# Gate and up products as three 256-column matmuls, their rows 192 bytes past the weights modulo 256

## Chip, core and metric

The kernel runs on one core of a Trainium2 chip. The metric is the device time of one execution in microseconds (us): 1508.79 us, the median of 3 runs (1508.03 to 1509.84).

The engines are named as in the profile: PE does matmuls and loads their stationary operand (PEld), DVE and ACT do elementwise work, POOL does little here, and SP issues nearly all loads from HBM.

## What is computed

Two transformer blocks follow each other on a sequence of 256 tokens of width 1024, all in float32. Six times the blocks go through the same feed-forward layer (FFN), with 2816 hidden columns:

```
h = h + 0.5 * (silu(n @ w_gate) * (n @ w_up)) @ w_down      # n = norm(h)
```

(In the second block the norm is shifted and scaled, and the 0.5 is multiplied by a gain.) Between the FFNs stand a convolution and linear-attention mixer, a gate with a projection, differential attention, and a spatial gating unit, each with projections of 1024 by 256 column chunks.

## The kernel before

**Three products for one.** PE gets every float32 matrix as two parts, a high part (rounded for PE's fast float32 form) and a low part (what the rounding left). A product is hi·hi + hi·lo + lo·hi. For weights, ACT makes the high part of a 1 MB chunk (`split` at line 536, a copy that rounds) and DVE the low part (`split` at line 993, a subtraction). The activations of an FFN lie in `xs`, as `xs_hi` and `xs_lo`, those of the other projections in `xs` or in `cs_hi`, `cs_lo`, and the product silu(gate)·up in `g_pair`, which holds high and low part too and lies over `cs` and `arena`.

**How one tile product is issued.** PE multiplies a stationary 128x128 weight tile by a moving operand of 128 rows (partitions) by some columns. Two forms occur:

- The joined form (`joined`, lines 1691 and 1692): the high weight tile meets the high and the low part of the activations in one matmul of 512 columns, and the low weight tile meets the high part in one of 256. The two halves of the PSUM bank then hold two sums that have to be added. It is used for all gate and up products behind the first chunk (`wide_joined`) and for the down product.
- The form of three (`mm3`, lines 1623 to 1625): three matmuls of 256 columns into the same 256 columns of PSUM: high tile by high part, high tile by low part, low tile by high part. It is used in the mixers and projections.

In both, one *group* is what one weight tile needs: k (of 8 row tiles) by nb (of 2 column tiles), 16 groups to a chunk of gate or up weights.

**The FFN.** It has 22 chunks of gate and up weights in turn (11 steps of a gate chunk and an up chunk), and 12 chunks of down weights. Weights go through a ring of three buffers (`raw`, `w_hi`, `w_lo`): SP loads chunk c into `raw` once DVE is done with chunk c-3 (line 383), ACT splits chunk c once PE is done with chunk c-3, and PE starts chunk c once DVE's low part of it is there. On the gate and up chunks, ACT copies the second half of each PSUM bank to SBUF (`gate_low` line 651, `up_low` line 661), and DVE adds it to the first half (`gate_sum` line 1086, `gu_mul` line 1091). ACT then takes the silu, DVE multiplies, and ACT and DVE split the product for the down matmuls. In the first four FFNs DVE also sums up the modulation of the second block from loads of 576 KB each (`ada`, line 1111). Four of the six FFNs (`DEFER`) start their first two chunks on rows that aren't normed yet (`wide_u`, 256 or 258 columns), and do the rest joined. So 122 of the 132 gate and up chunks are in the joined form.

**Where things lie.** A partition of SBUF is laid out by the order of the `sb(...)` calls. All tensors up to `xs` are whole multiples of 256 bytes apart, and each weight tile starts at a multiple of 512 bytes in its buffer. In what follows the *distance* is the address of a moving row minus that of the weight tile, modulo 256. Rows of `xs` are `XS_ROW = T + 16` floats, 1088 bytes, so the row of k = 0 is at distance 0, that of k = 1 at 64, then 128, 192, and from k = 4 on the same again. Rows of `cs` and of `g_pair` are 1024 bytes and all at distance 0. Where the weights are the moving operand (`token_major`, attention's `value`) it goes the other way round.

Of the kernel before, what the change touches and what calls it, by code (L numbers as in the profile page):

```python
# [88 lines left out]
UP_NO = [sum(STEPS - (m in DEFER) for m in range(n) if STAGES[m][0] == "ffn") for n in range(len(STAGES))]  # L89
GATE_NO = [(STEPS - 1) * f for f in FFN_NO]  # L90
# [38 lines left out]
XS_ROW = T + 16  # L129
# [4 lines left out]
def two_blocks(nc, a, out):  # L134

    with ExitStack() as ctx:
# [24 lines left out]
        ada_flat = sb("ada", [P, 4 * D])  # L161
# [5 lines left out]
        consts = sb("consts_sb", [P, 6, P])  # L167
        tri, low_mask, up_mask, ident, causal, pair_ones = (consts[:, i, :] for i in range(6))
        ones_d = sb("ones_d", [P, P])
        ones_c = sb("ones_c", [P, P])  # L170
# [24 lines left out]
        def carve(n, rows=P):  # L195
# [9 lines left out]
        w_glr = carve(KT * 16).rearrange("p (k n) -> p k n", k=KT)  # L205

# [34 lines left out]
        b_mix = ada_flat[0:2, 2 * D + KT * P:2 * D + 2 * KT * P]  # L241
# [34 lines left out]
        gate_copied, gate_summed, up_copied, up_summed = \  # L276
            (sem(s) for s in ("gate_copied", "gate_summed", "up_copied", "up_summed"))
# [67 lines left out]
        def sides(a):  # L345

            at = GATE_UP_AT[a % 3]
            return banks8[:, at:at + 2, 0:T], banks8[:, at:at + 2, T:2 * T]
# [123 lines left out]
        def _(pool):  # L472
# [14 lines left out]
            pool.dma_start(consts[:, :, :], a["consts"]).then_inc(consts_in, 16)  # L487
# [39 lines left out]
        def _(act):  # L527
# [113 lines left out]
            def ffn(n):  # L641
# [6 lines left out]
                def gate_low(s):  # L648
# [4 lines left out]
                def silu_of_sum(s):  # L653
                    act.wait_ge(gate_summed, GATE_NO[n] + s)
                    act.activation(silu_g[:, :], silu_g[:, :], ACT.Silu).then_inc(silu_done, 1)

                def up_low(s):
# [1616 lines left out]
```

## Time and profile before

| | us |
|---|---|
| median of 3 runs | 1508.79 |
| the profiled execution | 1507.29 |
| its span in the trace | 1505.5 |
| PE busy | 1473.1 |
| DVE busy | 1177.2 |
| ACT busy | 820.0 |

PE is busy in 98% of the span. Matmuls overlap in the pipeline, so the mean duration of one (some 280 ns for 256 columns) isn't what it costs. What it costs is the time from its start to the start of the next. The rows below give these starts, either as a first and a last start with a count, or one by one.

### The profile page before, as it was taken

The numbers are of one execution on the slowest core, as the hardware profiler recorded it, in microseconds if no ns is written. First come the engines' busy times: TensorE is split into PE (matmuls) and PEld (weight loads), VectorE is DVE, ScalarE is ACT, GpSimd is POOL, SyncE is SP. The second block draws the span as 40 slices with busy tenths as digits, with TensorE's granted clock in tenths as the row PEclk, the third lists the DMA queues.
The fourth block names the chain that finished last, engine by engine and source line by source line (L and its number), as shares of the span: only waits on it lengthen the run. The fifth ranks groups of instructions, "written<-read, shape, count | busy, mean of one in ns | idle before, by whom it ended". The sixth has DMA issues, their size and how long they took to land.

```text
span 1505.5 us, 22326 instructions
## 1 busy us (share of the span) xinstructions
PE 1473.1 (98%) x9258; PEld 1314.9 (87%) x9258; DVE 1177.2 (78%) x1394; ACT 820.0 (54%) x998; POOL 49.6 (3%) x40
## 2 busy tenths in 40 slices
PE   7999999899999999999999899999999999999998
PEld 6888889898888998888888888889888889988887
DVE  6988889689889778889767798898866566786654
ACT  6655354575553575554577665555655445565442
POOL 1000015200000000000000000000000000000000
PEclk9999999999999999999999999999999999999999
DMA  8988955279889559889534398897655555465551
GB/s 287 310 295 287 339 194 167 84 250 313 297 284 330 178 191 303 296 289 311 168 113 142 128 304 294 288 325 253 191 188 182 184 166 169 141 221 180 186 184 68
DMA packets 275972, 341.69 MB, mean 227 GB/s; under 512 B 6931, under 2 KB 256939, under 8 KB 275872
## 3 DMA queue, kind: packets, MB, share of 16 engines
q1 hardware_dynamic: 273904, 334.74, 67.3%
q0 software_dynamic: 1968, 5.54, 1.1%
q8 instruction: 73, 1.20, 0.3%
q14 instruction: 27, 0.22, 0.0%
HBM read 339.18 MB, written 2.63 MB: 227 GB/s over the span
## 4 chain that ended last, share of the span: by engine, by line
PE 86%; DVE 7%; ACT 4%; issue 1%; DMA 1%; DVEq 0%; SPq 0%; ACTq 0%
PE banks L1691 43%; PE banks L1692 22%; PE banks L1623 5%; PE banks L1624 5%; PE banks L1625 5%; DVE w_lo L993 1%; ACT w_hi L536 1%; DVE xn L1064 1%; DVE ada_acc L1111 1%; ACT xs L566 1%; DVE x_res L1137 1%; PE banks L1763 1%; ACT xn L555 1%; DVE xs L1012 1%; DMA ada<-in_ada_w 0%
## 5 line engine op out<-in xcount | busy, mean ns | idle before, releaser
L1691 PE MATMUL banks<-xs,w_hi 128*128 128x512 f32 x1952 | 682.7, 393 | 3.2 <-DVE w_lo L993 3.0
L993 DVE TENSOR_TENSOR w_lo<-raw,w_hi 128x2048 fp32r<-128x2048 f32 (+1 forms) x241 | 537.9, 2237 | 161.5 <-ACT w_hi L536 161.3
L536 ACT ACTIVATE w_hi<-raw 128x2048 fp32r<-128x2048 f32 (+1 forms) x249 | 464.8, 1870 | 214.9 <-PE banks L1692 169.7
L1692 PE MATMUL banks<-xs,w_lo 128*128 128x256 f32 x1952 | 547.6, 281 | 0.0
L1691 PEld LDWEIGHTS banks<-xs,w_hi 128*128 128x128 f32 x1952 | 366.4, 188 | 88.4 <-DVE w_lo L993 4.3
L1691 PE MATMUL banks<-g_pair,w_hi 128*128 128x512 f32 x1056 | 366.9, 391 | 0.0
L1692 PEld LDWEIGHTS banks<-xs,w_lo 128*128 128x128 f32 x1952 | 366.8, 188 | 0.0
L1692 PE MATMUL banks<-g_pair,w_lo 128*128 128x256 f32 x1056 | 295.7, 280 | 0.0
L1691 PEld LDWEIGHTS banks<-g_pair,w_hi 128*128 128x128 f32 x1056 | 197.5, 187 | 43.2
L1692 PEld LDWEIGHTS banks<-g_pair,w_lo 128*128 128x128 f32 x1056 | 199.6, 189 | 0.0
L1111 DVE SCALAR_TENSOR_TENSOR ada_acc<-ada,c_act,ada_acc 128x1152 f32<-128x1152 f32 x124 | 175.2, 1413 | 12.3 <-DMA ada<-in_ada_w 9.7
L661 ACT ACTIVATE gu<-banks 128x512 f32<-128x512 f32 x62 | 37.1, 599 | 142.1 <-PE banks L1692 142.1
L651 ACT ACTIVATE silu_g<-banks 128x512 f32<-128x512 f32 x60 | 35.9, 598 | 134.6 <-PE banks L1692 134.6
L1623 PE MATMUL banks<-xs,w_hi 128*128 128x256 f32 x352 | 101.9, 289 | 1.0 <-DVE xs L1012 1.0
L1624 PE MATMUL banks<-xs,w_hi 128*128 128x256 f32 x352 | 98.7, 280 | 0.0
L1625 PE MATMUL banks<-xs,w_lo 128*128 128x256 f32 x352 | 98.7, 280 | 0.0
L1623 PEld LDWEIGHTS banks<-xs,w_hi 128*128 128x128 f32 x352 | 66.3, 188 | 4.2 <-issue 3.9
L1091 DVE TENSOR_TENSOR gu<-banks,gu 128x512 f32<-128x512 f32 x62 | 42.8, 691 | 31.3 <-ACT gu L661 31.3
L1624 PEld LDWEIGHTS banks<-xs,w_hi 128*128 128x128 f32 x352 | 66.2, 188 | 1.0 <-issue 1.0
L1625 PEld LDWEIGHTS banks<-xs,w_lo 128*128 128x128 f32 x352 | 66.4, 189 | 0.0
L1623 PE MATMUL banks<-cs_hi,w_hi 128*128 128x256 f32 x176 | 52.2, 296 | 9.4 <-DVE cs_lo L1011 7.2
L1086 DVE TENSOR_TENSOR silu_g<-banks,silu_g 128x512 f32<-128x512 f32 x60 | 41.2, 687 | 19.1 <-ACT silu_g L651 19.1
(302 smaller groups left out, 1694.9 us busy)
## 6 DMA issues: line engine op xcount, KB each, us to landing
ada<-in_ada_w SPq DMA_DIRECT2D x128, 576.0 KB, 6.9
raw<-in_ffn_wg SPq DMA_DIRECT2D x44, 1024.0 KB, 5.5
raw<-in_ffn_wu SPq DMA_DIRECT2D x44, 1024.0 KB, 5.5
raw<-in_ffn_w_in SPq DMA_DIRECT2D x43, 1024.0 KB, 7.1
raw<-in_ffn_wd SPq DMA_DIRECT2D x32, 1024.0 KB, 5.2
raw<-in_ffn_w_out SPq DMA_DIRECT2D x16, 1024.0 KB, 6.4
raw<-in_ffn_wd SPq DMA_DIRECT2D x16, 768.0 KB, 4.9
raw<-in_attn_w_qkv SPq DMA_DIRECT2D x12, 1024.0 KB, 5.3
```

The source lines that it names most:

```text
L536: act.activation(w_hi[:, s, 0:width(c)], raw[:, s, 0:width(c)], ACT.Copy).then_inc(hi_ready, 1)
L651: act.activation(two(silu_g), sides(2 * s)[1], ACT.Copy).then_inc(gate_copied, 1)
L661: act.activation(two(gu), sides(2 * s + 1)[1], ACT.Copy).then_inc(up_copied, 1)
L993: dve.tensor_tensor(w_lo[:, s, 0:width(c)], raw[:, s, 0:width(c)], w_hi[:, s, 0:width(c)].bitcast(F32), ALU.subtract).then_inc(lo_ready, 1)
L1086: dve.tensor_tensor(two(silu_g), sides(2 * s)[0], two(silu_g), ALU.add).then_inc(gate_summed, 1)
L1091: dve.tensor_tensor(two(gu), sides(2 * s + 1)[0], two(gu), ALU.add).then_inc(up_summed, 1)
L1111: ins = dve.scalar_tensor_tensor(out=ada_acc[:, :], in0=w, scalar=by, in1=ada_acc[:, :], op0=ALU.mult, op1=ALU.add)
L1623: pe.matmul(out_, a_hi, b_hi, start=start, stop=False, skip_group_check=True)
L1624: pe.matmul(out_, a_hi, b_lo, start=False, stop=False, skip_group_check=True)
L1625: return pe.matmul(out_, a_lo, b_hi, start=False, stop=stop, skip_group_check=True)
L1691: pe.matmul(o, wh[:, k, m], pair, start=first, stop=False, skip_group_check=True)
L1692: return pe.matmul(o[:, 0:T], wl[:, k, m], pair[:, 0, :], start=False, stop=last, skip_group_check=True)
```

## The change

Gate and up products take the form of three in place of the joined one (`wide_tiles` for `wide_joined`). Their sum is then whole in 256 columns of each PSUM bank, so ACT takes the silu from PSUM in one step (`gate_silu`) and DVE multiplies from PSUM in one step (`gu_mul`), and the two copies on ACT and the two sums on DVE of each step go. The down product stays joined.

The tensors are laid out anew. `ones_d` and `ones_c` (512 bytes each) now lie ahead of `g_pair`, so `g_pair` is still at distance 0. A pad of 48 floats (192 bytes) ahead of `cs` puts `cs`, and behind it `arena`, `xs` and `p_hi`, `p_lo`, at distance 192. Rows of `xs` are 1280 bytes, five times 256, so every k is at 192. Where weights are the moving operand, the distance is 64. To make room, three of six constant tiles move into `arena` (`masks`, a second small load on POOL's queue), `ada` shrinks, and `b_mix` moves. The filler matmuls of line 1771 read 384 columns for 512.

```
-XS_ROW = T + 16
+XS_ROW = T + 64
+CS_LEAD = 48
...
-        xs = sb("xs", [P, 2, KT, XS_ROW], F32R)
-        xs_hi, xs_lo = xs[:, 0, :, 0:T], xs[:, 1, :, 0:T]
-        p_hi = sb("p_hi", [P, 2, T], F32R)
-        p_lo = sb("p_lo", [P, 2, T], F32R)
+        ones_d = sb("ones_d", [P, P])
+        ones_c = sb("ones_c", [P, P])
         with nc.sbuf_tensor("g_pair", [P, 2, 2 * STEPS, T], F32R) as g_pair:
             pass
+        sb("cs_lead", [P, CS_LEAD])
         cs_hi = sb("cs_hi", [P, KT, T], F32R)
         cs_lo = sb("cs_lo", [P, KT, T], F32R)
...
         arena = sb("arena", [P, ARENA])
+        xs = sb("xs", [P, 2, KT, XS_ROW], F32R)
+        xs_hi, xs_lo = xs[:, 0, :, 0:T], xs[:, 1, :, 0:T]
+        p_hi = sb("p_hi", [P, 2, T], F32R)
+        p_lo = sb("p_lo", [P, 2, T], F32R)
...
-            pool.dma_start(consts[:, :, :], a["consts"]).then_inc(consts_in, 16)
+            pool.dma_start(consts[:, :, :], a["consts"][:, 3:6, :]).then_inc(consts_in, 16)
+            pool.dma_start(masks, a["consts"][:, 0:3, :]).then_inc(consts_in, 16)
...
-                    act.activation(two(silu_g), sides(2 * s)[1], ACT.Copy).then_inc(gate_copied, 1)
...
+                    act.activation(two(silu_g), tiles_of(2 * s), ACT.Silu).then_inc(silu_done, 1)
...
-                    dve.tensor_tensor(two(gu), sides(2 * s + 1)[0], two(gu), ALU.add).then_inc(up_summed, 1)
-                    dve.wait_ge(up_summed, done)
+                    dve.wait_ge(chunks_done, c0 + 2 * s + 2)
+                    if s0 + s:
+                        dve.wait_ge(gulo_ready, s0 + s)
                     dve.wait_ge(silu_done, s0 + s + 1)
-                    dve.tensor_tensor(gu[:, :], gu[:, :], silu_g[:, :], ALU.mult).then_inc(gu_ready, 1)
+                    dve.tensor_tensor(two(gu), tiles_of(2 * s + 1), two(silu_g), ALU.mult).then_inc(gu_ready, 1)
...
-                    ins = joined(banks8[:, at + nb, :], s, k, nb, xs[:, :, k, 0:T], k == 0, k == KT - 1)
+                    m = slice(nb * P, (nb + 1) * P)
+                    ins = mm3(banks8[:, at + nb, 0:T], wh[:, k, m], wl[:, k, m], xs_hi[:, k, :], xs_lo[:, k, :],
+                              k == 0, k == KT - 1)
```

On DVE, one step (a gate chunk and an up chunk) of the first FFN's loop is this before; `w_lo` is the split, `ada_acc` the modulation:

```order
L1086 TENSOR_TENSOR silu_g<-banks,silu_g 128x512 [waits gate_copied]
L993 TENSOR_TENSOR w_lo<-raw,w_hi 128x2048 [waits hi_ready]
L1111 SCALAR_TENSOR_TENSOR ada_acc<-ada,c_act,ada_acc 128x1152 [waits ada_step,ada_in1]
L1091 TENSOR_TENSOR gu<-banks,gu 128x512 [waits up_copied]
L1094 TENSOR_TENSOR gu<-gu,silu_g 128x512 [waits silu_done,up_summed]
L993 TENSOR_TENSOR w_lo<-raw,w_hi 128x2048 [waits hi_ready]
L1111 SCALAR_TENSOR_TENSOR ada_acc<-ada,c_act,ada_acc 128x1152 [waits ada_step,ada_in2]
L1011 TENSOR_TENSOR g_pair<-gu,g_pair 128x512 [waits guhi_ready]
```

and this after:

```order
L981 TENSOR_TENSOR w_lo<-raw,w_hi 128x2048 [waits hi_ready]
L1094 SCALAR_TENSOR_TENSOR ada_acc<-ada,c_act,ada_acc 128x1152 [waits ada_step,ada_in0]
L1077 TENSOR_TENSOR gu<-banks,silu_g 128x512 [waits silu_done,gulo_ready,chunks_done]
L981 TENSOR_TENSOR w_lo<-raw,w_hi 128x2048 [waits hi_ready]
L1094 SCALAR_TENSOR_TENSOR ada_acc<-ada,c_act,ada_acc 128x1152 [waits ada_step,ada_in1]
L999 TENSOR_TENSOR g_pair<-gu,g_pair 128x512 [waits guhi_ready]
```

The two sums are gone, and the multiplication waits for PE's chunk itself (`chunks_done`) in the place where the sum of up waited for ACT's copy of it.

On ACT, the same step is this before; `w_hi` is the split, `gate_low` and `up_low` are the two rows that read `banks`:

```order
L651 ACTIVATE silu_g<-banks 128x512 [waits gu_ready,chunks_done]
L536 ACTIVATE w_hi<-raw 128x2048 [waits chunks_done,raw_in2]
L655 ACTIVATE silu_g<-silu_g 128x512 [waits gate_summed]
L661 ACTIVATE gu<-banks 128x512 [waits gulo_ready,chunks_done]
L536 ACTIVATE w_hi<-raw 128x2048 [waits chunks_done,raw_in0]
L665 ACTIVATE g_pair<-gu 128x512 [waits gu_ready]
```

and, with the first row of the next step, this after:

```order
L657 ACTIVATE g_pair<-gu 128x512 [waits gu_ready]
L653 ACTIVATE silu_g<-banks 128x512 [waits gu_ready,chunks_done]
L538 ACTIVATE w_hi<-raw 128x2048 [waits chunks_done,raw_in0]
L538 ACTIVATE w_hi<-raw 128x2048 [waits chunks_done,raw_in1]
L657 ACTIVATE g_pair<-gu 128x512 [waits gu_ready]
```

The silu stands where the copy of the gate stood, ahead of the split, and no row of ACT waits for a sum of DVE any more.

## Rows read from the trace of the kernel before

**Rows 1.** The page: busy us (share of span) xcount; chain that ended last.
```profile
PE 1473.1 (98%) x9258; PEld 1314.9 (87%) x9258; DVE 1177.2 (78%) x1394; ACT 820.0 (54%) x998; POOL 49.6 (3%) x40
...
PE 86%; DVE 7%; ACT 4%; issue 1%; DMA 1%; DVEq 0%; SPq 0%; ACTq 0%
```
**Rows 2.** Waits, PE's own: who was waited for, us in total, times, longest.
```profile
PE banks L1623 <- DVE cs_lo L1011: 7.2, 2, 5.0
...
PE banks L1691 <- DVE w_lo L993: 3.0, 4, 1.2
```
**Rows 3.** Groups by line: xcount, busy us, mean ns, idle before and its releaser.
```profile
L1691 PE MATMUL banks<-xs,w_hi 128*128 128x512 f32 x1952 | 682.7, 393 | 3.2 <-DVE w_lo L993 3.0
...
L1623 PE MATMUL banks<-xs,w_hi 128*128 128x256 f32 x352 | 101.9, 289 | 1.0 <-DVE xs L1012 1.0
...
L1623 PE MATMUL banks<-cs_hi,w_hi 128*128 128x256 f32 x176 | 52.2, 296 | 9.4 <-DVE cs_lo L1011 7.2
```
**Rows 4.** One line's matmuls in a stretch, xcount, first and last start: gate and up, joined.
```profile
L1691 PE MATMUL banks<-xs,w_hi x288: 387/393/397, 559.8 to 660.0; 128*128 128x512 f32 x144
```
**Rows 5.** The same of a down product (joined, distance 0).
```profile
L1691 PE MATMUL banks<-g_pair,w_hi x121: 391/391/391, 667.3 to 708.9; 128*128 128x512 f32 x121
```
**Rows 6.** The same of the form of three on `xs` in the mixer.
```profile
L1624 PE MATMUL banks<-xs,w_hi x75: 274/282/283, 211.6 to 237.8; 128*128 128x256 f32 x75
```
**Rows 7.** Timeline, mixer's output projection (`cs`, distance 0): start us, us, engine, line.
```profile
299.85 0.28 PE L1623 MATMUL banks<-cs_hi,w_hi 128*128 128x256 f32 x1
...
306.33 0.28 PE L1623 MATMUL banks<-cs_hi,w_hi 128*128 128x256 f32 x1
```
**Rows 8.** Timeline, attention's first q chunk, from its start and at its end.
```profile
728.14 0.36 PE L1623 MATMUL banks<-xs,w_hi 128*128 128x256 f32 x1 [0.97 <-DVE xs L1012]
...
733.33 0.28 PE L1623 MATMUL banks<-xs,w_hi 128*128 128x256 f32 x1
...
733.68 0.28 PE L1623 MATMUL banks<-xs,w_hi 128*128 128x256 f32 x1
...
734.36 0.28 PE L1623 MATMUL banks<-xs,w_hi 128*128 128x256 f32 x1
```
**Rows 9.** Timeline, attention, k = 7 of its third chunk, and the next chunk's first.
```profile
740.15 0.28 PE L1623 MATMUL banks<-xs,w_hi 128*128 128x256 f32 x1
...
740.38 0.28 PE L1625 MATMUL banks<-xs,w_lo 128*128 128x256 f32 x1
...
740.84 0.28 PE L1623 MATMUL banks<-xs,w_hi 128*128 128x256 f32 x1
```
**Rows 10.** Waits of SP's queue: the loads of weights.
```profile
SPq L383 <- DVE w_lo L993: 1094.6, 231, 19.8
```
**Rows 11.** Windows: stretch, busy us (xcount) by engine, granted clock, DMA share, GB/s.
```profile
470.00:488.00 18.00, 18.00 (x106) 15.87 (x105) 16.04 (x18) 6.78 (x6) 0.00 (x0) 1.00 0.97 346
575.00:675.00 100.00, 100.00 (x575) 87.79 (x574) 86.87 (x70) 51.09 (x51) 0.00 (x0) 1.00 0.88 293
```
**Rows 12.** Windows that hold the mixer's and attention's waits.
```profile
250.00:300.00 50.00, 45.05 (x358) 42.19 (x357) 37.29 (x85) 28.79 (x47) 14.20 (x4) 0.97 0.33 106
...
800.00:850.00 50.00, 44.86 (x350) 40.77 (x349) 33.44 (x66) 34.58 (x70) 0.00 (x0) 1.00 0.30 96
```
**Rows 13.** Groups by line: the copies on ACT and the sums on DVE.
```profile
L661 ACT ACTIVATE gu<-banks 128x512 f32<-128x512 f32 x62 | 37.1, 599 | 142.1 <-PE banks L1692 142.1
L651 ACT ACTIVATE silu_g<-banks 128x512 f32<-128x512 f32 x60 | 35.9, 598 | 134.6 <-PE banks L1692 134.6
...
L1091 DVE TENSOR_TENSOR gu<-banks,gu 128x512 f32<-128x512 f32 x62 | 42.8, 691 | 31.3 <-ACT gu L661 31.3
...
L1086 DVE TENSOR_TENSOR silu_g<-banks,silu_g 128x512 f32<-128x512 f32 x60 | 41.2, 687 | 19.1 <-ACT silu_g L651 19.1
```
**Rows 14.** Groups by line and form: weights moving, and the deferred chunks of 258 columns.
```profile
L1623 PE MATMUL banks<-w_hi,xs 128*128 128x256 f32 x160 | 46.6, 291 | 1.0 <-DVE xs L1012 1.0
...
L1661 PE MATMUL banks<-xs,w_hi 128*128 128x258 f32 x96 | 25.8, 290 | 0.0
```

More of the change, by code:

```diff
@@ L88 @@
 AFTER_NO = [sum(AFTER_FFN[:n]) for n in range(len(STAGES))]
-UP_NO = [sum(STEPS - (m in DEFER) for m in range(n) if STAGES[m][0] == "ffn") for n in range(len(STAGES))]
-GATE_NO = [(STEPS - 1) * f for f in FFN_NO]
 def rows_of(a):
@@ L166, in two_blocks @@
         cols = sb("cols_sb", [P, NCOLS])
[L167 to L170, printed above, removed]
+        consts = sb("consts_sb", [P, 3, P])
+        ident, causal, pair_ones = (consts[:, i, :] for i in range(3))
         ones_v = sb("ones_v", [P, P])
@@ L205, in two_blocks @@
         w_glr = carve(KT * 16).rearrange("p (k n) -> p k n", k=KT)
+        masks = carve(3 * P).rearrange("p (i n) -> p i n", i=3)
+        tri, low_mask, up_mask = (masks[:, i, :] for i in range(3))
         top[0] = 0
@@ L240, in two_blocks @@
         w_mix = ada_flat[:, 2 * D:2 * D + KT * P].rearrange("p (g t) -> p g t", g=KT)
-        b_mix = ada_flat[0:2, 2 * D + KT * P:2 * D + 2 * KT * P]
+        top[0] = KEPT
+        b_mix = carve(KT * P, 2)
         top[0] = 0
@@ L343, in conv_acc, with tiles_of @@
             return bank[4 + k // 2][:, k % 2 * T:(k % 2 + 1) * T]
-        def sides(a):
+        def tiles_of(a):
             at = GATE_UP_AT[a % 3]
-            return banks8[:, at:at + 2, 0:T], banks8[:, at:at + 2, T:2 * T]
+            return banks8[:, at:at + 2, 0:T]
         def two(t):
@@ L646, in ffn, with gate_silu @@
                     act.wait_ge(cols_in, 16)
-                def gate_low(s):
+                def gate_silu(s):
                     act.wait_ge(chunks_done, c0 + 2 * s + 1)
                     act.wait_ge(gu_ready, s0 + s)
-                    act.activation(two(silu_g), sides(2 * s)[1], ACT.Copy).then_inc(gate_copied, 1)
[L653 to L657, printed above, removed]
-                    act.wait_ge(chunks_done, c0 + 2 * s + 2)
-                    if s0 + s:
-                        act.wait_ge(gulo_ready, s0 + s)
-                    act.activation(two(gu), sides(2 * s + 1)[1], ACT.Copy).then_inc(up_copied, 1)
+                    act.activation(two(silu_g), tiles_of(2 * s), ACT.Silu).then_inc(silu_done, 1)
                 def gu_high(s):
@@ L676, in ffn @@
                     act.wait_ge(chunks_done, c0 + 1)
-                    act.activation(two(silu_g), sides(0)[0], ACT.Silu).then_inc(silu_done, 1)
+                    act.activation(two(silu_g), tiles_of(0), ACT.Silu).then_inc(silu_done, 1)
                     if n == 0:
@@ L693, in ffn @@
                     if a % 2:
-                        gate_low(a // 2)
-                    elif a > 2 or not d:
-                        up_low(a // 2 - 1)
+                        gate_silu(a // 2)
                     split(c0 + a + 2)
-                    if a % 2:
-                        silu_of_sum(a // 2)
-                    else:
+                    if a % 2 == 0:
                         gu_high(a // 2 - 1)
@@ L1387, in mix @@
                 conv(6)
-                dve.wait_ge(consts_in, 16)
+                dve.wait_ge(consts_in, 32)
                 chosen(0)
@@ L1692, in joined, with wide_tiles @@
                 return pe.matmul(o[:, 0:T], wl[:, k, m], pair[:, 0, :], start=False, stop=last, skip_group_check=True)
-            def wide_joined(s, at, n, each, halves=False):
+            def wide_tiles(s, at, n, each, halves=False):
+                wh, wl = lin(s, w_hi), lin(s, w_lo)
                 order = [(k, nb) for k in range(KT) for nb in range(2)] if each or halves else \
@@ L1732, in norm @@
                 if n and not after:
[L1733 removed]
+                    pe.wait_ge(consts_in, 32)
                 if JOINT[n]:
@@ L1770, in norm @@
                     for _ in range(FILL):
-                        pe.matmul(bank[MISC][:, :], ones_d[:, :], consts[:, 0:4, :], start=True, stop=True,
+                        pe.matmul(bank[MISC][:, 0:3 * P], ones_d[:, :], consts[:, :, :], start=True, stop=True,
                                   skip_group_check=True)
```

19 lines of the change are left out of this document (5 added, 14 removed).

## The prediction

> **What bounds the kernel now.** I read the page first. PE is busy for 1473.1 of 1505.5 us, and the chain that ended last is 86% PE [rows 1]. So PE sets the time, and the other engines count only where PE waits for them. It hardly does: its longest wait in total is 7.2 us in the mixers, and on the gate and up chunks it waits 3.0 us in four pieces, as many as there are FFNs that start deferred [rows 2]. The granted clock is at its full 2.4 GHz in the stretches that I use [rows 11]. Busy time alone doesn't say how fast PE goes, since matmuls overlap. So next I took the starts of one line's matmuls.
>
> In the joined form on `xs`, 288 groups start between 559.8 and 660.0 us, 287 steps in 100.2 us: **349.1 ns a group** [rows 4]. The down product, the same two matmuls, takes 41.6 us for 120: **346.7 ns** [rows 5]. The first sees its rows at distances 0, 64, 128 and 192 in turn, the second always at 0. The form of three on `xs` in the mixer takes 26.2 us for 74 groups: **354 ns**, or 118 a matmul [rows 6]. The form of three on `cs`, always at distance 0, takes 6.48 us for 18 groups (the loop has one row of line 1623 to a group): 360 ns, **120 a matmul** [rows 7].
>
> At the distances that it has now, the form of three is thus slower than the joined one, by 5 ns a group on `xs`. Whether the change gains depends on one number that no long stretch of the trace shows: the step at a constant distance of 192.
>
> There are short stretches of it. In attention's q and k chunks the two column tiles of one k follow each other, so six matmuls in a row have one distance. The chunk that starts at 728.14 has 48 matmuls and its last six, from 733.68 to the next chunk's first at 734.36, are k = 7, at 192. They take 0.68 us: **113.3 ns each**. The three ahead of them (k = 6, distance 128) take 0.35 us, 116.7 each [rows 8]. In the third chunk k = 7 begins at 740.15 with steps of some 0.12, and from its third matmul on four steps take 0.46 us, 115 each by these rounded starts [rows 9]. So at 192 the step falls to about 113 and stays there, and at 0 it stays at 120. I take 113.3 for a long stretch at 192, since the longest undisturbed piece gives it; its bounds are 113 and, if the stretch drifts back, 120.
>
> A rule of the Trainium skill speaks against this. It says ("TensorE: Matmul & The Clock Gate", Step-by-step: what each phase is for) that loading the next tile's weights takes no SBUF bandwidth from the running matmul, as PE reads the two through independent ports; then no address would matter. Its gap of N/2.4 + 2.5 ns (same page, Back-to-back issue gap) gives, as an estimate, 327.5 ns for three matmuls of 256 and 325.0 for the joined pair, so the change would cost 2.5 x 1952 = 4.9 us. The trace disagrees: the same form takes 120 ns at one distance and 113.3 at another.
>
> **The change part by part.**
>
> Gate and up products. There are 1952 joined groups [rows 3], and each goes from 349.1 to 3 x 113.3 = 340 ns: 9.1 x 1952 = **17.8 us less**. All of it lies on PE's path while PE doesn't wait. In the four deferred FFNs the chunk ahead of PE's wait for `w_lo` [rows 2] gains nothing, since DVE's work sets the end there, nor does the first FFN's second chunk: 5 chunks of 16 groups by 9.1 ns, 0.7 us given back.
>
> The form of three elsewhere goes to 192 too. On `xs` there are 352 groups [rows 3], from 354 to 340: 14 x 352 = 4.9 us. On `cs` there are 176 [rows 3], from 360 to 340: 20 x 176 = 3.5 us. Not all of that counts. In the mixer and in attention PE stands idle for some 5 us out of 50 [rows 12], so there other engines set part of the pace. By the code, 112 of the `xs` groups are the mixer's, whose waits come behind them, and I give them nothing (1.6 us). Attention has 128 on `xs` and 64 on `cs`, worth 1.8 + 1.3 = 3.1 us between many waits, and I count half. So 8.4 - 1.6 - 1.5 = **5.3 us less**, with 0 and 8.4 as ends.
>
> What I count at nothing: matmuls with the weights moving (160 groups [rows 14], now mixed, then at 64) and the deferred chunks' first two (128 groups by the code, 96 of them of 258 columns [rows 14]). Bounds for both are the steps at 113.3 and 120 against 118 now, -14 to +6 ns a group: -4.0 to +1.7 us over 288 groups. They are nearest to what they are now. The remaining small forms (128 groups on lines 1644, 1661 and 1680 and on `p`) stand mostly behind waits for single tiles.
>
> Work taken off ACT and DVE. ACT's copies are 37.1 + 35.9 us, DVE's sums 42.8 + 41.2 us [rows 13], in all 73 and 84 us. PE waits 3.0 us in the whole run for DVE's weights on these chunks, so this is off the path and brings nothing. It gives room: in a step of two chunks, 11.17 us now and 10.88 then, DVE works 9.7 us now (86.87 in 100 us [rows 11]) and 1.4 less then. So neither turns into the bound. What is added is `gu_mul`'s wait for the chunk on DVE, in the place of a wait for ACT's copy of the same chunk; behind it is queued the next split, which needs the same chunk done (its buffer of `w_hi` is freed by it). The silu on ACT stands ahead of a split that waits for the same gate chunk. So both waits end when the next row's would have ended anyhow.
>
> Loads. PE asks for a chunk every 5.44 us in place of 5.59, so the 293 GB/s of a stretch with modulation loads [rows 11] become 293 x 349.1/340 = 301. In another stretch the same queue moves 346 GB/s at a share of 0.97 [rows 11], and the queue's waits are for DVE to free a buffer, 1094.6 us [rows 10], not for data. Hidden. POOL's extra load of 192 KB comes with the first loads of all and is needed by PE only after its first chunk; nothing. The filler matmuls end inside waits; nothing.
>
> The sum: 17.8 - 0.7 + 5.3 = 22.4 us. The profiled execution took 1507.3, so 1484.9, and as the median of the runs stands 1.5 above it, **1486 us**.
>
> **The rivals.**
>
> *The rate doesn't follow the distance.* The 113 could belong to the change from one distance to the next (attention's rows come from 128 to 192) and not to 192 itself. Then a long stretch takes what the form of three takes elsewhere, 118 to 120. At 118, gate and up go to 354: +4.9 x 1952 = 9.6 us and nothing else moves, **1518 us**. At 120, it is 360, +21.3 us, and **1530** or a little over. It decides from 349.1/3 = 116.4 ns on. For it: nothing shows more than six matmuls at 192. Against it: at 0 the stretch of 54 holds 120 exactly, so a constant distance does settle at a rate, and the six at 192 show no drift from 113.3. Slower, 0.10. The Trainium skill's rule above belongs beside this one, as by it the distance means nothing.
>
> *It settles between.* A stretch at 192 alternates between 113 and 120 and averages 116 to 117. Gate and up gain nothing, the others some 3 us: **1505**. 0.05.
>
> *DMA becomes the bound* in the first four FFNs, 82 of the 122 chunks, if 293 GB/s is near what loads of these shapes allow. Then 82 x 16 x 9.1 = 11.9 us of the gain stay in waits for `raw`: **1498**. Against it the 346 GB/s. 0.08.
>
> *Everything counts*: all of 8.4 us and the -4.0 us too. 17.8 - 0.7 + 8.4 + 4.0 = 29.5 us, **1479**. This is the near edge of the forecast and not a case apart.
>
> **How the numbers follow.** The forecast (1478 to 1493) has 0.77. The ranking is by how directly rows show each: the step at 192 is read, the waits are few, the DMA margin is read. With the DMA case, 1477 to 1499 holds 0.85, which leaves the middle and slow cases out. What a measurement of this kernel can tell from no change is about 0.2%, 3 us. Faster by over that: 0.77 + 0.08 and 0.03 of the middle case, 0.88. Within it: the other 0.02. Slower: 0.10.
>
> **What would show it.** In the profile after, a long stretch of line 1605 (the first of three) in a gate and up stage should show 340 ns from start to start, 50 us should hold 147 groups where it held 143, and the down product should still show 346.7. The projections on `cs` should show 113 in place of 120. PE's busy share should stay at 97 to 98%, with its waits for `w_lo` not above 5 us. I am wrong if a gate and up group takes over 345 ns, or if it takes 340 and PE waits for `w_lo` in the first four FFNs (then it is loads), or if the mixers give all of their gain back.

## The result, and the profile after

The changed kernel takes **1494.92 us**, the median of seven runs (1490.24 to 1506.12), against 1508.79 us before. The ratio is 0.9925 with a 95% interval of 0.9901 to 0.9949. It is faster, by 13.9 us between the medians (some 11 us by the ratio), where the sum of the prediction gave 22.4. Its runs also lie further apart, 15.9 us from lowest to highest, where seven runs of the kernel before, beside them, lie within 4.2 us. The profiled execution took 1504.42 us (span 1502.6), near the slow end, so it must be read against 1484.9, the sum for a profiled execution.

The page of the changed kernel: busy us (share of span) xcount, and the chain that ended last.

```profile
PE 1468.5 (98%) x11210; PEld 1392.9 (93%) x11210; DVE 1094.0 (73%) x1272; ACT 757.1 (50%) x876; POOL 50.2 (3%) x41
...
PE 89%; ACT 5%; DVE 5%; issue 1%; DMA 0%; SPq 0%; DVEq 0%; ACTq 0%
```

Against [rows 1], DVE is lighter by 83 us, about what its removed sums took (84), and ACT by 63, some 10 less than the rows of its copies add up to (73). PE still sets the time. PE's own waits are what they were in [rows 2]:

```profile
PE banks L1605 <- DVE cs_lo L999: 7.4, 3, 5.0
...
PE banks L1605 <- DVE w_lo L981: 3.5, 3, 1.4
```

So the missing time isn't in waits. It is in the steps. These are line 1605's matmuls (the first of three) in long stretches of the gate and up chunks, one for each FFN in order: duration min/median/max in ns, first and last start.

```profile
L1605 PE MATMUL banks<-xs,w_hi x207: 276/276/276, 59.8 to 129.8; 128*128 128x256 f32 x104
...
L1605 PE MATMUL banks<-xs,w_hi x213: 281/281/281, 359.9 to 434.9; 128*128 128x256 f32 x107
...
L1605 PE MATMUL banks<-xs,w_hi x250: 276/276/276, 569.8 to 654.4; 128*128 128x256 f32 x125
...
L1605 PE MATMUL banks<-xs,w_hi x199: 281/281/281, 899.9 to 969.9; 128*128 128x256 f32 x199
...
L1605 PE MATMUL banks<-xs,w_hi x199: 281/281/281, 1090.0 to 1160.0; 128*128 128x256 f32 x199
...
L1605 PE MATMUL banks<-xs,w_hi x227: 281/281/281, 1350.1 to 1429.9; 128*128 128x256 f32 x114
```

The first FFN makes 206 steps in 70.0 us, **340 ns** a group, and so does the third (249 in 84.6). The other four take **353 to 354 ns** (198 steps in 70.0 us in the fourth and fifth). There is nothing between, and each FFN keeps its value from its fourth chunk, or an earlier one, to its last. The median duration marks the two: 276 ns in the quick rhythm, 281 in the slow one. A chunk of 16 groups is 5.44 us in the one and 5.65 in the other, where it was 5.59 before.

The windows of a quick and of a slow stretch: us, then busy us (xcount) of PE, PEld, DVE, ACT and POOL, granted clock, DMA share, GB/s.

```profile
60.00:160.00 100.00, 100.00 (x811) 97.16 (x810) 79.17 (x60) 44.62 (x37) 0.00 (x0) 1.00 0.91 302
...
900.00:1000.00 100.00, 100.00 (x777) 96.53 (x777) 76.73 (x58) 44.55 (x41) 0.00 (x0) 1.00 0.88 293
```

The granted clock is the same, PE is never idle in either, and the loads move 302 and 293 GB/s. Both windows run on into the down product.

The down product, joined and at distance 0, has two rhythms too. The same view of line 1673, for the fourth FFN, the fifth and the sixth:

```profile
L1673 PE MATMUL banks<-g_pair,w_hi x64: 395/398/403, 989.7 to 1011.9; 128*128 128x512 f32 x64
...
L1673 PE MATMUL banks<-g_pair,w_hi x108: 391/391/391, 1184.7 to 1221.8; 128*128 128x512 f32 x108
...
L1673 PE MATMUL banks<-g_pair,w_hi x115: 395/398/403, 1449.7 to 1490.0; 128*128 128x512 f32 x115
```

The fifth shows the 346.7 ns of [rows 5] (107 steps in 37.1 us), the fourth and the sixth 352 to 354 ns (114 steps in 40.3 us). The first three are quick, but in the second and the third some thirty groups at the end, behind a wait of PE, are slow. The projections on `cs` do what was expected. These are the first and the last of thirty starts of line 1605 in the mixer's output projection:

```profile
295.98 0.28 PE L1605 MATMUL banks<-cs_hi,w_hi 128*128 128x256 f32 x1
...
305.83 0.28 PE L1605 MATMUL banks<-cs_hi,w_hi 128*128 128x256 f32 x1
```

29 steps in 9.85 us are 340 ns, where [rows 7] had 360.

### The profile page after: what moved, and what is told of

It is laid out like the page before. It is cut to its first block, busy times and chain, and to the rows that moved or that the text cites. A ratio compares the mean times of both kernels' runs of the same rounds, so it can differ in the third digit from the quotient of the medians.

```text
span 1502.6 us, 25924 instructions
## 1 busy us (share of the span) xinstructions
PE 1468.5 (98%) x11210; PEld 1392.9 (93%) x11210; DVE 1094.0 (73%) x1272; ACT 757.1 (50%) x876; POOL 50.2 (3%) x41
## 4 chain that ended last, share of the span: by engine, by line
PE 89%; ACT 5%; DVE 5%; issue 1%; DMA 0%; SPq 0%; DVEq 0%; ACTq 0%
PE banks L1605 20%; PE banks L1606 19%; PE banks L1607 19%; PE banks L1673 16%; PE banks L1674 8%; ACT w_hi L538 1%; DVE xn L1052 1%; DVE w_lo L981 1%; ACT xs L568 1%; ACT xn L557 1%; PE banks L1748 1%; DVE xs L1000 1%; PE banks L2047 0%; ACT L587 0%; PE banks L1662 0%
## 5 line engine op out<-in xcount | busy, mean ns | idle before, releaser
L1605 PE MATMUL banks<-xs,w_hi 128*128 128x256 f32 x2304 | 646.4, 281 | 5.0 <-DVE w_lo L981 3.5
L1606 PE MATMUL banks<-xs,w_hi 128*128 128x256 f32 x2304 | 642.5, 279 | 0.0
L1605 PEld LDWEIGHTS banks<-xs,w_hi 128*128 128x128 f32 x2304 | 435.3, 189 | 9.5 <-issue 4.7
L1606 PEld LDWEIGHTS banks<-xs,w_hi 128*128 128x128 f32 x2304 | 432.7, 188 | 1.0 <-issue 1.0
L1094 DVE SCALAR_TENSOR_TENSOR ada_acc<-ada,c_act,ada_acc 128x1152 f32<-128x1152 f32 x124 | 175.2, 1413 | 12.3 <-DMA ada<-in_ada_w 10.5
L1077 DVE TENSOR_TENSOR gu<-banks,silu_g 128x512 f32<-128x512 f32 x62 | 42.5, 685 | 16.7 <-PE banks L1607 16.7
L1606 PE MATMUL banks<-cs_lo,w_hi 128*128 128x256 f32 x176 | 50.5, 287 | 0.0
L1607 PE MATMUL banks<-cs_hi,w_lo 128*128 128x256 f32 x176 | 50.5, 287 | 0.0
L1605 PE MATMUL banks<-w_hi,xs 128*128 128x256 f32 x160 | 46.2, 289 | 1.4 <-DVE xs L1000 1.4
L1605 PEld LDWEIGHTS banks<-cs_hi,w_hi 128*128 128x128 f32 x176 | 35.0, 199 | 11.7 <-issue 8.5
L1315 DVE SCALAR_TENSOR_TENSOR banks<-arena,cols_sb,banks 128x226 f32<-128x226 f32 (+29 forms) x120 | 45.7, 461 | 0.0
L999 DVE TENSOR_TENSOR g_pair<-gu,g_pair 128x512 fp32r<-128x512 f32 x66 | 45.1, 684 | 0.0
```

Of the source, the lines that this page charges most:

```text
L999: return dve.tensor_tensor(out_lo, t, hi.bitcast(F32), ALU.subtract)
L1077: dve.tensor_tensor(two(gu), tiles_of(2 * s + 1), two(silu_g), ALU.mult).then_inc(gu_ready, 1)
L1094: ins = dve.scalar_tensor_tensor(out=ada_acc[:, :], in0=w, scalar=by, in1=ada_acc[:, :], op0=ALU.mult, op1=ALU.add)
L1315: ins = dve.scalar_tensor_tensor(out=acc if back else conv_y[:, k, :], in0=glu[:, k, 0:T - back], scalar=col("conv_w", k * CONV + step), i ...
L1605: pe.matmul(out_, a_hi, b_hi, start=start, stop=False, skip_group_check=True)
L1606: pe.matmul(out_, a_hi, b_lo, start=False, stop=False, skip_group_check=True)
```

## The experiments

Two theories were put against each other after this profile. **Phase**: at one distance PE's stream of matmuls has two rhythms that hold themselves, and how the stream starts after PE's last stall picks one. **Surroundings**: the slow FFNs have something that slows them, such as the deferred start, the loads, or what ACT and DVE do beside PE. All four slow FFNs of the profile above were deferred ones, which speaks for the second. Besides, the parts of the change were to be told apart: the form, the distance, and the relief of ACT and DVE.

**The changed kernel once more.**

> The changed kernel once more, for a second profile. Its first profile showed gate and up chunks of 5.44 us (340 ns a group) in the first and third FFN, and of 5.65 us (353 ns) in the four FFNs that start deferred. Theory A: at distance 192 PE's stream has two stable rhythms, 340 and 353 ns a group, and which one an FFN gets depends on the phase in which PE comes out of its last stall; then some of the four deferred FFNs show 5.44 this time, and the time of a run differs by about 4 us for each FFN that changes (20 chunks of 0.21 us). Theory B: something in the deferred FFNs themselves (the 258-column matmuls ahead of them, the loads or the engines' work there) keeps them slow; then all four show 5.65 again and the first and third 5.44.

1496.18 us (1495.99 to 1500.24), ratio 0.9922 (0.9907 to 0.9937). The gate and up stretches of the second FFN (deferred) and the third (not deferred):

```profile
L1605 PE MATMUL banks<-xs,w_hi x213: 276/276/276, 360.0 to 432.0; 128*128 128x256 f32 x107
...
L1605 PE MATMUL banks<-xs,w_hi x246: 281/281/281, 569.9 to 656.5; 128*128 128x256 f32 x123
```

They have changed places: 212 steps in 72.0 us are 340 ns, 245 in 86.6 us 353. In this execution the third, fourth and sixth FFN were slow. The same program does other things to the same FFN, so the deferred start is not the cause.

The two traces also show where the choice falls. These are the third and the fourth chunk of the second FFN, in the first profile and then in this one:

```profile
L1605 PE MATMUL banks<-xs,w_hi x16: 276/276/276, 321.1 to 326.2; 128*128 128x256 f32 x16
L1605 PE MATMUL banks<-xs,w_hi x15: 281/281/384, 327.7 to 332.7; 128*128 128x256 f32 x15
...
L1605 PE MATMUL banks<-xs,w_hi x16: 276/276/276, 322.3 to 327.4; 128*128 128x256 f32 x16
L1605 PE MATMUL banks<-xs,w_hi x15: 276/276/384, 328.9 to 333.8; 128*128 128x256 f32 x15
```

In both executions the third chunk is quick. Then PE waits for DVE's `w_lo`, and a step takes 1.5 us. Behind that wait the first execution goes on slow (281) and the second quick (276). In the five profiles with this gate and up code, no stretch of gate and up changes its rhythm at any other place than such a wait.

**The form alone**, at the distances of before.

```
-XS_ROW = T + 64
+XS_ROW = T + 16
...
-        sb("cs_lead", [P, CS_LEAD])
```

> The form of three for gate and up, but rows of xs as before (272 floats, distances 0, 64, 128, 192 in turn) and cs and p at distance 0. Both theories: about 118 ns a matmul as in the mixer before, 354 ns a group for 349.1, so 4.9 x 1952 = 9.6 us slower than the kernel before (1518 us, ratio 1.006), down at 346.7. If the gain came from the form or from the work taken off ACT and DVE and not from the distance, it would be faster than before.

1518.96 us, ratio 1.0068 (1.0053 to 1.0083).

```profile
L1604 PE MATMUL banks<-xs,w_hi x278: 278/280/282, 569.9 to 668.2; 128*128 128x256 f32 x139
```

277 steps in 98.3 us, 355 ns a group. This kernel has all of the relief on ACT and DVE and is slower than before. The 5.8 ns a group by 1952 groups are 11.3 us, and the gate and up stages of the six FFNs are 11.3 us longer in this trace than in that of before. So the relief is worth nothing here, and the form brings a gain only with the distance.

**The layout alone**: the joined form, the new distances.

```
-XS_ROW = T + 16
+XS_ROW = T + 64
+CS_LEAD = 48
...
+        sb("cs_lead", [P, CS_LEAD])
```

> The joined form for gate and up as before, but the new layout (xs, cs and p at distance 192, g_pair at 0). The projections gain what they gain in the changed kernel, 3 to 8 us. Theory 1: a weight load costs the stream 16 cycles less of 2.4 GHz (6.7 ns) at 192 than at 0 in the joined form too; then a group of gate and up takes about 333 to 340 ns and the kernel is 20 to 30 us faster than before, faster than the changed one. Theory 2: the joined form gains nothing from 192; a group stays at 347 to 350 and the kernel is 3 to 8 us faster.

1517.55 us, ratio 1.0061 (1.0044 to 1.0078): both expectations missed. Gate and up, then the down product:

```profile
L1697 PE MATMUL banks<-xs,w_hi x255: 397/397/398, 570.0 to 659.7; 128*128 128x512 f32 x128
...
L1697 PE MATMUL banks<-g_pair,w_hi x72: 395/398/403, 679.8 to 704.9; 128*128 128x512 f32 x72
```

Gate and up take 353 ns (254 steps in 89.7 us). So 192 is no better address for all forms: it suits the form of three and is bad for the joined one. And the down product, with nothing changed in it, now takes the slow rhythm. That costs 1952 x 4 + 1056 x 6.6 ns = 14.8 us, less what the projections gain (8.9 us are left between the medians).

**The step by distance, measured apart.** Behind the changed kernel's end, 160 trials run while all else is idle: 36 matmuls in the form of three (six trials for each of 16 distances) or 12 joined groups (four trials each), on one weight tile after another. Each trial waits for a copy on DVE, which has seventeen lengths in turn. The kernel's time holds the trials and isn't compared.

```
+TRIALS = [(4 * d, pair) for pair, count in ((0, 6), (1, 4)) for r in range(count) for d in range(16)]
...
+                        ins = mm3(bank[0][:, 0:T], tile_at(2 * i), tile_at(2 * i + 1), rows_at(0, o), rows_at(1, o),
+                                  i == 0, i == 11)
...
```

> The changed kernel with 160 short trials behind its end, when all other engines and loads are idle. Each trial is a stretch of 36 matmuls of 256 columns in the form of three (96 trials) or of 12 joined groups (64 trials), with one constant distance of 0 to 240 bytes in steps of 16, behind a wait of PE for DVE. Theory A (two rhythms by the phase out of a stall): at 192 some of six trials settle at 113.3 ns a matmul and others at 117.7, and at 0 all settle at 120. Theory B (the slow rhythm comes from the surroundings in the deferred FFNs): at 192 all six settle at 113.3. The program is longer by about 600 us; its time says nothing else.

Settled values, in ns: for the form of three the mean of the last nine steps, for a joined group that of the last six.

| distance | form of three, one matmul | joined, one group |
|---|---|---|
| 0 | 120.0 (five of six) | 346.7 three times, 353.3 once |
| 32 | 116.6 to 117.8 | 346.7 |
| 64 | 117.8 | 349 to 353 |
| 96 | 119.6 to 120.4 | 350.0 |
| **112** | **113.3, all six** | 353.3 |
| 128 | 118.6 to 119.1 | 351 |
| 160 | 117.1 to 118.6 | **346.7, all four** |
| **192** | **113.3 five times, 117.8 once** | 353.3 |
| 224 | 118.1 to 118.8 | 353.3 |

At the seven distances left out, the form of three took 116.6 to 119.8, except one trial of six at 16, which took 113.3, and a joined group 346.7 to 360.0. The sixth trial at 0 was the first of all: most of its steps took 213 ns, at a granted clock of 0.52, which is the level of 1.2 GHz.

Two trials at 192, a quick one and a slow one. Of each stand two starts of the first of three matmuls, with nine matmuls from the one to the other:

```profile
1636.49 0.28 PE L1612 MATMUL banks<-w_lo,w_hi 128*128 128x256 f32 x1
...
1637.51 0.28 PE L1612 MATMUL banks<-w_lo,w_hi 128*128 128x256 f32 x1
...
1714.92 0.28 PE L1612 MATMUL banks<-w_lo,w_hi 128*128 128x256 f32 x1
...
1715.98 0.28 PE L1612 MATMUL banks<-w_lo,w_hi 128*128 128x256 f32 x1
```

Nine matmuls take 1.02 us (113.3 each) in the one and 1.06 us (117.8) in the other, with the same operands and nothing else running. So the two rhythms belong to PE's stream itself, and loads and elementwise work are not needed for them. At 112 only the quick one was seen. The first steps of a trial are uneven: at 192 it took up to five of them until the step held at 113.3, at 0 up to ten until it held at 120.0.

**More trials around 112 and 192**, the same code with another list.

```
+TRIALS = [(o, 0) for r in range(12) for o in (28, 48, 26, 27, 29, 30)] + [(o, 1) for r in range(8) for o in (0, 8, 36, 40)]
```

> The trials behind the end once more: form of three, twelve trials each at distances 104, 108, 112, 116, 120 and 192, and joined, eight trials each at 0, 32, 144 and 160. If 112 has one rhythm alone, all twelve settle at 113.3 there, and of twelve at 192 some two settle at 117.8. Joined at 0: most at 346.7 and some at 353.3 (one of four before); at 32, 144 and 160 all at 346.7. Rival: 112 was chance, and some of twelve settle slower.

At 112 all twelve trials took 113.3 to 113.4. At 192 seven took 113.3 and five 117.8, where some two slow ones had been expected. Four bytes beside 112 the gain is gone: 120.0 at 108, 121.7 to 122.2 at 116. Joined groups at 0 took 346.7 four times and 353.3 four times; at 32, 144 and 160 they took 346.7 every time.

**The pad at 28 floats for 48**, meant to put `xs` and `cs` at 112.

```
-CS_LEAD = 48
+CS_LEAD = 28
```

> The changed kernel with the pad ahead of cs at 28 floats in place of 48, so xs, cs and p lie at distance 112; nothing else. In the trials behind the end, all six at 112 settled at 113.3 ns a matmul, where one of six at 192 settled at 117.8. If the rhythm alone is what the changed kernel lacks, all six FFNs show chunks of 5.44 us in the profile, in every run, and the time is the forecast of the prediction: 1486 us (1482 to 1489), ratio 0.983 to 0.987, with runs within 0.3% of each other. Rival: 112 too has a slow rhythm that six trials missed, or long stretches beside the other engines' work drift; then some FFNs show 5.65 or more, and it stays at 1492 to 1500 as the changed kernel.

1525.52 us, ratio 1.0103 (1.0086 to 1.012). The edit did not do what it was meant to: the pad of 112 bytes was laid out as 128, so the rows lay at 128.

```profile
L1605 PE MATMUL banks<-xs,w_hi x281: 279/281/285, 569.8 to 669.5; 128*128 128x256 f32 x141
```

280 steps in 99.7 us are 356 ns, or 118.7 a matmul, which is the table's value at 128. So the kernel follows the table, if not as planned.

**The down product in the form of three, with that pad ahead of `g_pair`**, met the same mishap:

```
+        sb("cs_lead", [P, CS_LEAD])
...
-        sb("cs_lead", [P, CS_LEAD])
...
+        wh, wl, m = lin(slot(a), w_hi), lin(slot(a), w_lo), slice(nb * P, (nb + 1) * P)
+        ins = mm3(banks8[:, DOWN_AT[pair] + nb, 0:T], wh[:, r, m], wl[:, r, m], g_pair[:, 0, k, :],
...
```

> As lead_112, and the down product in the form of three too, with the pad ahead of g_pair, so that g_pair lies at 112 as well; DVE adds one sum to the residual in place of two. A group of down goes from 346.7 to 340 ns: 6.7 ns by 1056 groups is 7.1 us less than lead_112, 1479 us (1475 to 1482), and a little more where DVE's adds at the end of an FFN stand on the path. Rival: the gain is eaten by the waits at the end of the FFNs, where DVE and ACT set the pace: then 1483 to 1486.

1527.41 us, ratio 1.0118 (1.0103 to 1.0133), with 356 ns in the down product as well. All it tells is that 128 is bad for that product too.

**A small matmul ahead of each chunk**, of 16 to 128 columns in turn, into a part of the bank that nobody reads.

```
+                if size and not (each or halves):
+                    pe.matmul(banks8[:, at, T:T + size], wh[:, 0, 0:P], xs_hi[:, 0, 0:size], start=True, stop=True,
...
```

> The changed kernel (distance 192) with one more matmul ahead of each gate and up chunk but the first of an FFN, of 16 to 128 columns (16 more with each chunk, by eight), into the unused half of a PSUM bank. It shifts the phase of the stream and changes nothing else. Theory A (the phase decides and holds): within one FFN the rhythm changes from chunk to chunk, and chunks of 340 ns a group stand beside chunks of 353. Theory B (something in the FFN decides): all chunks of one FFN have the same rhythm, as without the added matmuls. 119 added matmuls of 30 to 120 ns cost 4 to 14 us.

1515.17 us, one run. From the sixth chunk on, the same chunks are quick and slow in all six FFNs: chunks 6 to 13 take 5.77, 5.58, 5.73, 5.76, 5.77, 5.57, 5.77 and 5.77 us from start to start, each with some 0.1 us for what was added. Before, a whole FFN kept one rhythm. So what is done to the stream sets the rhythm, and the FFN's place in the kernel doesn't. In the first FFN the matmul of 48 columns stands ahead of the third chunk. The second and the third chunk:

```profile
L1605 PE MATMUL banks<-xs,w_hi x14: 276/276/277, 22.3 to 26.7; 128*128 128x256 f32 x14
...
L1605 PE MATMUL banks<-xs,w_hi x15: 281/281/282, 27.5 to 32.5; 128*128 128x256 f32 x15
```

Here the 48 columns lead from the quick rhythm into the slow one, and so they do in the third FFN. Ahead of the 11th and the 19th chunk of all six FFNs they lead from the slow one into the quick one. So they turn the rhythm over, 14 times of 14.

**One such matmul for each FFN**, of 48 columns, ahead of its fifth chunk.

```
+                    wide_tiles(slot(a), GATE_UP_AT[a % 3], n, False, c0 + a == 1, 48 if a == 4 else 0)
```

> The changed kernel (distance 192) with one added matmul of 48 columns ahead of the fifth gate and up chunk of each FFN, into the unused half of a PSUM bank: six added matmuls in all. In the run with one ahead of each chunk, 48 columns led into the fast rhythm every time, whatever the rhythm before. If the phase decides and holds, chunks from the fifth on show 5.44 us in all six FFNs, down groups 346.7 ns, and the time is what the changed kernel would take without its slow stretches: 1504.4 less 80 chunks by 0.21 us and some 2 us of down, plus 6 x 0.12 us: 1486 us (1483 to 1489), runs within 0.3%. Rival: the rhythm doesn't hold over a whole FFN without more kicks, or other engines throw it back; then some FFNs show 5.65 and it stays at 1490 to 1500.

1511.04 us (1509.43 to 1514.78, eleven runs), ratio 1.0019 (1.001 to 1.0028): slower by 16 us than without those six matmuls. The timeline of PE around the first of them:

```profile
37.80 0.28 PE L1605 MATMUL banks<-xs,w_hi 128*128 128x256 f32 x1
...
38.14 0.28 PE L1605 MATMUL banks<-xs,w_hi 128*128 128x256 f32 x1
...
38.48 0.18 PE L1680 MATMUL banks<-xs,w_hi 128*128 128x48 f32 x1
38.51 0.36 PE L1605 MATMUL banks<-xs,w_hi 128*128 128x256 f32 x1
...
38.95 0.28 PE L1605 MATMUL banks<-xs,w_hi 128*128 128x256 f32 x1
...
39.30 0.28 PE L1605 MATMUL banks<-xs,w_hi 128*128 128x256 f32 x1
...
39.65 0.28 PE L1605 MATMUL banks<-xs,w_hi 128*128 128x256 f32 x1
```

and the same line's stretches on both sides:

```profile
L1605 PE MATMUL banks<-xs,w_hi x32: 276/276/277, 27.6 to 38.1; 128*128 128x256 f32 x32
...
L1605 PE MATMUL banks<-xs,w_hi x173: 281/281/282, 38.9 to 99.7; 128*128 128x256 f32 x173
```

31 steps in 10.5 us are 339 ns ahead of it, 172 in 60.8 us are 353 behind it. The profile shows this in all six FFNs, which all came in quick, and the slow rhythm then holds to the last up chunk. This missed what was expected. The expectation had misread the run before: 48 columns lead into the quick rhythm only from the slow one, and here each FFN was quick ahead of them. For the phase theory it is the plainest sign: one matmul of some 0.1 us decides the rhythm of the eighteen chunks behind it. 6 x 18 x 0.21 = 23 us on top of a kernel that is quick throughout (1488, below) is 1511.

**`xs` and `cs` truly at 112**, by views that begin inside a larger tensor.

```
+SHIFT = 28
+XS_SHIFT = 60
...
+        cs_flat = sb("cs", [P, SHIFT + 2 * KT * T], F32R)
...
+        xs = sb("xs", [P, 2, KT, XS_ROW], F32R)[:, :, :, XS_SHIFT:XS_SHIFT + T + 2]
```

> The changed kernel with xs and cs at a true distance of 112 (shifted within their tensors; in lead_112 the pad was rounded up to a multiple of 32 bytes, so that its operands lay at 128, whose trials took 118.8 ns a matmul and whose gate and up chunks took 5.70 us). In 18 trials of 18 at 112 the matmul settled at 113.3 to 113.4 ns. So all six FFNs should show 5.44 us in every run: 1485 us (1482 to 1488), ratio 0.982 to 0.986, and runs within 0.3%. Rival: long stretches beside the other engines' work don't hold it; then 1490 or more.

1493.27 us (1492.67 to 1493.67), ratio 0.9896 (0.9881 to 0.9911). Gate and up, then down:

```profile
L1606 PE MATMUL banks<-xs,w_hi x241: 275/275/275, 569.9 to 651.5; 128*128 128x256 f32 x121
...
L1674 PE MATMUL banks<-g_pair,w_hi x74: 395/398/403, 675.9 to 701.7; 128*128 128x512 f32 x74
```

Gate and up take 340 ns in all six FFNs, and the runs lie within 1.0 us again. But the down product, at distance 0, took the slow rhythm in all six (73 steps in 25.8 us, 353 ns): 1056 x 6.6 ns = 7.0 us of the 8 by which the expected 1485 was missed.

**With `g_pair` at 160**, where the joined trials had one value. Against the kernel before it, `SHIFT` grows so that `cs` stays at 112.

```
-SHIFT = 28
+SHIFT = 52
+LEAD = 40
...
+        sb("lead", [P, LEAD])
```

> As at_112 (gate and up in the form of three at distance 112, the down product joined), with g_pair moved from distance 0 to 160. In at_112 all gate and up chunks took 5.44 us, but all down chunks went into the joined form's slow rhythm, 353 ns a group in place of 346.7. In the trials the joined form took 346.7 at 160 in 12 trials of 12, and at 0 either. If the rhythm at 0 is all that at_112 lacks, down chunks show 5.55 us in all six FFNs and the time is 6.6 x 1056 = 7 us less than at_112, the forecast of the prediction: 1486 us (1484 to 1489). Rival: the down product's rhythm is set by something else than its distance (the form ahead of it, the engines' work at the end of the FFN); then 1493 again.

1488.28 us (1486.52 to 1489.06), ratio 0.9863 (0.9847 to 0.988).

```profile
L1608 PE MATMUL banks<-xs,w_hi x206: 275/275/275, 570.0 to 639.7; 128*128 128x256 f32 x103
...
L1676 PE MATMUL banks<-g_pair,w_hi x102: 391/392/392, 1439.7 to 1474.7; 128*128 128x512 f32 x102
```

340 ns and, for the down product, 346.5 (101 steps in 35.0 us). In this execution every FFN does what the prediction had assumed of the changed kernel. It is 5.0 us less than with `g_pair` at 0, where 7 were expected; in the traces the down products are 6.6 us shorter.

**All at 112 and all in the form of three**, the down product too, whose sum then needs one addition to the residual on DVE for two.

```
...
+        with nc.sbuf_tensor("g_pair", [P, SHIFT + 2 * 2 * STEPS * T], F32R) as g_flat:
+            g_pair = g_flat[:, SHIFT:].rearrange("p (h k t) -> p h k t", h=2, k=2 * STEPS)
...
-                    for side in range(2):
+                    for side in range(1):
...
```

> As at_112, with the down product in the form of three at distance 112 too and one addition to the residual on DVE in place of two. A group of down goes from 346.7 to 340 ns: 6.7 x 1056 = 7.1 us less than at_112, and somewhat more where DVE's additions at the end of an FFN stand on the path: 1477 us (1474 to 1480). Rival: the waits at the end of the FFNs take the gain back: 1481 to 1485.

**1476.64 us** (1475.23 to 1478.3), ratio **0.9787** (0.9774 to 0.98), the fastest of all and 18 us below the changed kernel. The down product and a window in the third FFN:

```profile
L1604 PE MATMUL banks<-g_pair,w_hi x74: 275/275/275, 669.9 to 694.7; 128*128 128x256 f32 x74
...
575.00:675.00 100.00, 100.00 (x885) 100.00 (x884) 79.44 (x58) 44.20 (x36) 0.00 (x0) 1.00 0.90 306
```

73 steps in 24.8 us, 340 ns in the down product too. The loads give 306 GB/s without a wait of PE for them. Of the 16.6 us below the kernel with `xs` at 112, the down product's step from 353.4 to 340 makes some 14 us. The addition that went may be behind the rest, but no run shows it by itself.

## Why the prediction was right and wrong

**The step that failed** is "So at 192 the step falls to about 113 and stays there". The quick rhythm was read rightly: 113.3 a matmul, 340 ns a group. What was wrong was to take it for the only one, from pieces of six matmuls. At 192 there is a second, of 117.8, and which one a whole FFN gets is decided where its stream starts anew behind a wait. A piece of six can't show this: in the trials up to five steps at 192 went by before either rhythm held. The second piece that the prediction read ([rows 9]; it lies in the second chunk, not the third) is as short.

The kernel before showed the trap, and I read past it. In the chunk of [rows 8], both the pieces k = 1 and k = 5 lie at distance 64:

```profile
729.13 0.28 PE L1624 MATMUL banks<-xs,w_hi 128*128 128x256 f32 x1
...
729.60 0.28 PE L1625 MATMUL banks<-xs,w_lo 128*128 128x256 f32 x1
...
732.30 0.28 PE L1624 MATMUL banks<-xs,w_hi 128*128 128x256 f32 x1
...
732.75 0.28 PE L1625 MATMUL banks<-xs,w_lo 128*128 128x256 f32 x1
```

Four steps take 0.47 us in the first and 0.45 us in the second, 118 and 113 ns: two steps at one distance. That was reason enough to doubt a single step at 192. It doesn't show two lasting rhythms at 64, where all six trials settled at 117.8. It shows that a piece this short need not show the step that lasts.

**The term of 17.8 us**, in the profiled execution: of the 122 chunks, the 42 of the first and the third FFN were quick and gained 42 x 16 x 9.1 ns = 6.1 us. The other four FFNs were slow from their fourth chunk on or longer, and their gate and up stages are 1.45, 1.81, 0.65 and 1.25 us longer than before, 5.2 us in all. So gate and up gained **some 1 us instead of 17.1**, which is the 17.8 less the 0.7 given back.

**The down product's 346.7** was "stays" in the forecast. Two of six FFNs took 353.3: 2 x 176 x 6.6 ns = 2.3 us lost, and the slow thirty groups of the second and the third make it 2.7. So a part that the change leaves alone paid too. In the kernel with the layout alone and in the one with `xs` at 112 it paid in every FFN.

**The projections** were to give 5.3 us and gave 4.2, by the stages' starts in the two traces (mixer 1.1, the gate's projection 0.5, attention 0.8, spatial gating 1.8). Another 0.5 us went at the kernel's start and end. With less rounding, 0.97 - 2.70 + 4.15 + 0.47 = 2.9 us, and the span fell from 1505.5 to 1502.6. The stages cover the whole span, so this sum must close; what it shows is that nearly all of the missing 20 us lie in the steps of gate and up and of the down product.

**The median** of 1494.92 is then a matter of how many FFNs are slow. Over five profiled executions of the same gate and up code (the two of the changed kernel, the two with trials behind it, and the one with six small matmuls, up to these) 4, 3, 2, 2 and 0 of six FFNs were slow, 2.2 on average. At 20 x 16 x 13.3 ns = 4.3 us each that is 9 us on top of the forecast's 1486, or of the 1488 that the kernel with one rhythm measured: 1495 to 1498. With so few executions this is no proof, but the size fits.

**What was right.** With one rhythm in each product, the kernel with `g_pair` at 160 takes 1488.28 us, 2.3 above the forecast. So the forecast was the time of a kernel that keeps the quick rhythm, and the changed one keeps it only in some FFNs. The first rival's arithmetic for a form of three at 118 gave 1518, and the form alone measured 1518.96. The copies and sums that went brought nothing, as said: the form alone has them gone too. The waits for `w_lo` are 3.5 us, where they were 3.0.

**The rivals.** *DMA becomes the bound* falls: the all-112 kernel draws 306 GB/s and PE waits as little as before. The median came near that rival's 1498 for another reason. *The rate doesn't follow the distance* falls by the trials (120.0 at 0, 113.3 at 112, with nothing else running), yet its 118 is what the slow rhythm costs. *It settles between* had the time of the profiled execution, 1505 against 1504.4, by luck: no stretch averages, each FFN takes one rhythm or the other, and the median is 10 us below that. A rival of that kind, with a price of 4.3 us for each FFN, was missing. All six together would have cost 26 us, and it should have had more than the 0.05.

The Trainium skill's rule ("TensorE: Matmul & The Clock Gate", Step-by-step: what each phase is for) says that the running matmul and the next weight load read through independent ports. Read as the prediction read it, that no address then matters, it does not fit the trials, where the address alone moves a matmul from 113.3 to 120.0.

**What stays open** is what in PE or in its reads of SBUF makes two rhythms, and why 112 has one and 108 and 116 none as quick. An overlap of the weight load's reads with the moving operand's would depend on addresses and on phase, but this is argued, not shown. Why the down product at distance 0 came in slow in all six FFNs behind a quick gate and up at 112, but not behind the quick FFNs of the changed kernel, is open too. So is whether 112 and 160 hold in every execution: one was profiled of each kernel, and the short spread of the four runs of each (1.0 to 3.1 us) speaks for it.

## What to carry to other kernels

A rate read from a few instructions is one rate at which they can go: before it is multiplied by thousands, look whether the same operands show another elsewhere in the trace, and give the second one a price. Where runs of a kernel spread more than those of the one before, compare like stretches within one profile: two sharp values for the same work mean a choice that the stream makes at its start, and a mean over it explains nothing. Then look for the setting that has one value (here 112 for the form of three, 160 for the joined one), and check the addresses that the tensors really got.

## What the runs showed of the hardware

- PE's step for 256 columns in this float32 form depends on the address of the moving rows against that of the weights, modulo 256: 113.3 ns at 112, 120.0 at 0 and at 108, up to 122.2 at 116, 120.0 or some 129 at 104. The joined form wants other addresses: 346.7 a group at 32, 144 and 160, 353.3 at 112 and 192.
- At some distances the stream has two rhythms that hold for hundreds of matmuls, 113.3 and 117.8 at 192 in the form of three, 346.7 and 353.3 ns a group at 0 in the joined form. The choice falls where the stream starts anew behind a wait. One matmul of 48 columns turned the rhythm over each time, in 20 places of two runs.
- A pad of 112 bytes between tensors took 128 bytes, so the rows behind it lay at another distance than the code says, and their matmul took 118.7 ns in place of 113.3.
